# A weight pipeline with a deeper split ring (six slots, was four) and fewer raw units (twelve, was sixteen)

## The chip, the cores and the metric

The kernel runs on one core of one Trainium2 chip. The metric is device time in microseconds (us) for one execution; lower is better. The time before is the median of three runs.

## The reference

One layer of a hybrid encoder over 256 positions of width 2048: an input projection, a long convolution and a gating unit, an output projection, and then a mixture of 16 experts in 4 groups. Each position goes to one group and to two of its four experts. What matters here is the last part:

```
grp = argmax(softmax(h @ w_rg + b_rg))             # one of 4 groups
le  = (h @ w_re[grp] + b_re[grp]);  top 2 of 4, softmax, times the group's probability -> comb
act = silu(h @ w_gate[e]) * (h @ w_up[e])          # w_gate, w_up: 2048 x 512 for each expert e
out = sum over e of (act * comb[e]) @ w_down[e]    # w_down: 512 x 2048
x   = x + out, then a final RMSNorm
```

All of it is float32. Sixteen experts of three 4 MB matrices are read: 201 MB.

## The kernel before

The kernel multiplies float32 with a fast format. Each operand is split in a high part (`hi`, rounded to the format) and a low part (`lo`, the rest), and hi*hi, lo*hi and hi*lo are summed in PSUM.

The weights come in *units* of 256 x 512 floats (512 KB, 4 KB in each partition). One unit goes through four queues, each in its own fixed order:

- SyncE issues the transfer into a *raw* slot (`load_m`, line 303), `RAW_M` = 16 slots in all. It waits until the unit that held the slot is done with, and then goes on to the next unit in order, so a transfer that waits holds up all later ones.
- ScalarE writes the high part into a slot of the *split ring* (`splits_m`, line 438), `SPLIT` = 4 slots in all. It waits for the landing and for TensorE to be done with the unit that held the ring slot (`unit_done`).
- VectorE writes the low part, raw minus high (line 820), and with it frees the raw slot (`lo_done`).
- TensorE multiplies (lines 1866, 1868, 1871) and counts `unit_done`.

An expert group has 96 units: for expert e, 8 of `w_gate` and 8 of `w_up` from unit `GATE_AT[e]` = 0, 16, 40, 64 on, and 8 of `w_down` from unit 32, 56, 80, 88 on. The four groups (called g0 to g3 here; "g1 u13" is unit 13 of g1) run one after another in one stream of units, without a break. `KINDS = [3, 2, 3, 2]`: in g0 and g2 a unit has 6 matmuls with 128 rows. In g1 and g3 the group's positions fit in 64 rows, both parts of the activations lie side by side in 128, and a unit has 4 matmuls.

In g1 and g3 one unit in each block of 8 (`WHOLE = [5]`: units 5, 13, 21, 29, 45, 53, 69 and 77 of the group) isn't split: TensorE multiplies it as it is (line 1860). Such a unit has no place in the split ring. Its raw slot is free only when TensorE has done with it, and the transfer that is to take the slot waits for that:

```
if u - RAW_M in whole_units(p):
    sp.wait_ge(unit_done, 8 * i8 + (u - RAW_M + 1))
else:
    sp.wait_ge(lo_done, split_count(i8, p, u - RAW_M))
```

All other work of the stage is hung into the same streams as *hooks*: "after unit u, do this". On ScalarE and VectorE the unit is the one they have just split, on TensorE the one it has just multiplied. Hooks that the change and the prediction touch:

- `scatter_last(s)`, s = 0 to 7, on TensorE after unit s + 3 of the next group: moves the group's result back to its positions (lines 1841, 1842). From s = 2 on it waits for `scatter_add(s - 2)`.
- `scatter_add(s)` on VectorE after unit s + 7: adds that to the residual (line 1326).
- `y_evac(q)`, q = 0 to 3, on ScalarE and then on VectorE (lines 672, 1319) after unit 93, 95 and units 1 and 2 of the next group (written 97, 98): takes the finished output out of PSUM. `y_evac(3)` waits for TensorE to be done with unit 95.
- `silu`, `gate_evac`, `silu_folded`, `act_first_half`, `product_folded`, `act_second_half`, `act_split_hi` and `act_split_lo` 11 to 15 units behind `GATE_AT[e]`, `up_evac` and `product` 19 behind it: the steps between the products with `w_gate`, `w_up` and `w_down`.
- `gather_next(q)` on TensorE after units 81, 84, 87, 90 (lines 1827), and its evacuation four units later on the other two: brings in the next group's positions.
- `perm_evac` on ScalarE after unit 19, which waits for a transpose that TensorE does after unit 15.

Of the kernel before, what the change touches and what calls it, by code (L numbers as in the profile page):

```python
# [33 lines left out]
P = 128  # L34
# [16 lines left out]
CONSTS = 10  # L51
UK = 2
RAW, SPLIT = 8, 4
RAW_M = 16
MAGIC = 1.5 * 2.0 ** 23
PI_HI = 6.28125
PI_LO = 2.0 * math.pi - PI_HI
# [43 lines left out]
def split_of(p, u):  # L101

    return u - sum(1 for n in whole_units(p) if n < u)


def slot_user(p, u):

    k = split_of(p, u) - SPLIT
    if k < 0:
        return k  # L110
    return next(w for w in range(u) if w not in whole_units(p) and split_of(p, w) == k)


def build(nc, x, w_in, w_hy_out, w_sg_out, w_out, w_gate, w_up, w_down, b_in, filt_w3, hy_skip,
# [4 lines left out]
    with ctx:  # L119
# [6 lines left out]
        def region(name, words, *layouts):  # L126

            made = []
            for layout in layouts:
                with ExitStack() as sub:  # L130
                    made.append([sub.enter_context(nc.sbuf_tensor(n, s, d)) for n, s, d in layout])
            sb(name, [P, words])
            return made
# [6 lines left out]
            "region_m", CT * L,  # L140
            [("mid_lo", [P, CT * L], F32R)],
            [("x_whole", [P, UK * max(len(WHOLE), 1), HALF], F32)])
        (feat_hi, feat_lo), (raw_more,) = region(
            "region_f", 2 * KD * L,
            [("feat_hi", [P, KD * L], F32R), ("feat_lo", [P, KD * L], F32R)],
            [("raw_more", [P, RAW_M - RAW, UK, N], F32)])
        (dft_f, dft_i, dec, w3s, hp_skip, odd), (lng, lnb, sgw), filt_mem, (gl_row, act_hi, act_lo) = region(
            "region_t", 8 * N,
            [("dft_f", [P, 2, L], F32), ("dft_i", [P, 4, P], F32), ("dec", [P, 2, N], F32), ("w3s", [P, N], F32),
# [81 lines left out]
        def slot_m(u):  # L231

            s = u % RAW_M
            return raw[:, s] if s < RAW else raw_more[:, s - RAW]

        def sp_units(i):

# [179 lines left out]
        def _(act):  # L417
# [14 lines left out]
            def splits_m(i8, i, p, lo_, hi_, hooks={}):  # L432

                for u in range(lo_, hi_):
                    if u not in whole_units(p):
                        act.wait_ge(ld[u % RAW_M], loaded_m(i, u))
                        act.wait_ge(unit_done, 8 * i8 + (slot_user(p, u) + 1))
                        nc.scalar.activation(w_hi[:, split_of(p, u) % SPLIT], slot_m(u), ACT.Copy).then_inc(hi_done, 1)  # L438
                    for f in hooks.get(u, ()):
                        f()  # L440

# [245 lines left out]
            def group(i8, i, p, first, last):  # L687
# [54 lines left out]
                                         ACT.Copy).then_inc(S["act_hi_s"], 1)  # L742

                if kind == 2:
                    hooks = {11: [lambda: gate_evac(0)], 19: [perm_evac]}
                    for e in range(1, PER):
                        hooks[GATE_AT[e] + 12] = [lambda e=e: silu_folded(e - 1), lambda e=e: gate_evac(e)]
                        hooks[GATE_AT[e] + 14] = [lambda e=e: act_first_half(e - 1)]
                    hooks[87] = [lambda: silu_folded(PER - 1)]
                    hooks[88] = [lambda: act_first_half(PER - 1)]  # L750
                    for e in range(PER):
                        hooks.setdefault(GATE_AT[e] + 19, []).append(lambda e=e: up_evac(e))
                else:
                    hooks = {11: [lambda: silu(0)], 19: [perm_evac]}
                    for e in range(1, PER):
                        hooks[GATE_AT[e] + 11] = [lambda e=e: act_split_hi(e - 1), lambda e=e: silu(e)]
                    hooks[87] = [lambda: act_split_hi(PER - 1)]
                if first and static_le(i, 0):
                    hooks[7] = [route_exp]
# [40 lines left out]
        def _(dve):  # L800
# [13 lines left out]
            def splits_m(i8, p, lo_, hi_, hooks={}):  # L814

                for u in range(lo_, hi_):
                    if u not in whole_units(p):
                        dve.wait_ge(hi_done, split_count(i8, p, u))
                        s = split_of(p, u) % SPLIT
                        V.tensor_tensor(w_lo[:, s], slot_m(u), w_hi[:, s], ALU.subtract).then_inc(lo_done, 1)  # L820
                    for f in hooks.get(u, ()):
                        f()

# [546 lines left out]
            def group(i8, i, p, first, last):  # L1370
# [42 lines left out]
                             38: [order_experts], 46: [order_caps], 52: [order_general]}  # L1413
                if kind == 3:
                    for e in range(PER):
                        hooks.setdefault(GATE_AT[e] + 19, []).append(lambda e=e: product(e))
                if kind == 2:
                    for e in range(1, PER):
                        hooks.setdefault(GATE_AT[e] + 13, []).append(lambda e=e: product_folded(e - 1))
                        hooks.setdefault(GATE_AT[e] + 15, []).append(lambda e=e: act_second_half(e - 1))  # L1420
                    hooks[87] = [lambda: product_folded(PER - 1)]
                    hooks[88] = [lambda: act_second_half(PER - 1)]
                else:
                    for e in range(1, PER):
                        hooks.setdefault(GATE_AT[e] + 11, []).append(lambda e=e: act_split_lo(e - 1))
                    hooks[87] = [lambda: act_split_lo(PER - 1)]
                if not first:
                    for s in range(8):
                        hooks.setdefault(s + 7, []).append(lambda s=s: scatter_add(i - 1, s, 2 + s % 2))
                if last:  # L1430
                    splits_m(i8, p, SPLIT, 96, {u: fs for u, fs in hooks.items() if u < 92})
                    for q, after in enumerate(((0, 1), (), (2, 3), (4, 5, 6, 7))):
# [46 lines left out]
        def _(pe):  # L1479
# [366 lines left out]
            def group(i8, i, p, first, last):  # L1846
# [5 lines left out]
                def products(u0, n, hi, lo, dst, start, stop, k0=0):  # L1852

                    for u in range(u0, u0 + n):
                        ks = [(j, k0 + UK * (u - u0) + j) for j in range(UK)]
                        opens, closes = start and u == u0, stop and u == u0 + n - 1
                        if u in whole_units(p):
                            pe.wait_ge(ld[u % RAW_M], loaded_m(i, u))
                            for j, k in ks:
                                last = mm(bank[0:HALF, dst], x_whole[:, k - UK * WHOLE[0]], slot_m(u)[:, j],  # L1860
                                          start=False, stop=False)
                        else:
                            s = split_of(p, u) % SPLIT
                            pe.wait_ge(hi_done, split_count(i8, p, u))
                            for j, k in ks:
                                mm(bank[:, dst], hi[:, k], w_hi[:, s, j], start=opens and j == 0, stop=False)  # L1866
                                if kind == 3:
                                    mm(bank[:, dst], lo[:, k], w_hi[:, s, j], start=False, stop=False)  # L1868
                            pe.wait_ge(lo_done, split_count(i8, p, u))
                            for j, k in ks:  # L1870
                                last = mm(bank[:, dst], hi[:, k], w_lo[:, s, j], start=False,  # L1871
                                          stop=closes and j == UK - 1)
                        last.then_inc(unit_done, 1)
                        for f in hooks.get(u, ()):
                            f()
# [204 lines left out]
```

## Time and profile before

| | us |
|---|---|
| median of 3 runs (1233.68 to 1233.8) | 1233.74 |
| time of the profiled execution | 1233.74 |
| its span in the profile | 1231.9 |
| the expert stage in the span (first unit of g0 to the last product) | about 682 to 1217 |
| TensorE busy | 1200.1 |
| VectorE busy | 933.2 |
| ScalarE busy | 722.6 |

Between the span and the time lie 1.8 us of start and end, which the change doesn't touch. The times of the rows are counted from the start of the span. TensorE's granted clock is at its higher level (2.4 GHz) through the stage. In the rows SyncE's queue is written SPq; a landing is when a transfer's last bytes were signalled.

### The profile page before, as it was taken

The numbers are of one execution on the slowest core, as the hardware profiler recorded it, in microseconds if no ns is written. First come the engines' busy times: TensorE is split into PE (matmuls) and PEld (weight loads), VectorE is DVE, ScalarE is ACT, GpSimd is POOL, SyncE is SP. The second block draws the span as 40 slices with busy tenths as digits, with TensorE's granted clock in tenths as the row PEclk, the third lists the DMA queues.
The fourth block names the chain that finished last, engine by engine and source line by source line (L and its number), as shares of the span: only waits on it lengthen the run. The fifth ranks groups of instructions, "written<-read, shape, count | busy, mean of one in ns | idle before, by whom it ended". The sixth has DMA issues, their size and how long they took to land.

```text
span 1231.9 us, 15766 instructions
## 1 busy us (share of the span) xinstructions
PE 1200.1 (97%) x5430; PEld 947.7 (77%) x5430; DVE 933.2 (76%) x1050; ACT 722.6 (59%) x826; POOL 5.6 (0%) x10
## 2 busy tenths in 40 slices
PE   7999999999999999999999999999999999999994
PEld 6788888768778788888888888886668788876663
DVE  4656766668867865556555899978999999798996
ACT  4654455443244244444444777776888677677885
POOL 0000000000000000000000000000000000000000
PEclk9999999999999999999999999999999999999997
DMA  9686656654454466677654999989999999989993
GB/s 328 195 284 185 191 174 183 200 174 147 146 162 154 135 206 196 198 258 240 195 177 137 349 387 387 390 274 345 402 402 386 386 386 387 380 284 378 401 395 115
DMA packets 153613, 329.54 MB, mean 267 GB/s; under 512 B 11484, under 2 KB 12221, under 8 KB 153026
## 3 DMA queue, kind: packets, MB, share of 16 engines
q1 hardware_dynamic: 148320, 319.85, 74.5%
q10 hardware_dynamic: 5218, 8.74, 2.1%
q8 instruction: 40, 0.66, 0.2%
q14 instruction: 35, 0.29, 0.1%
HBM read 326.46 MB, written 2.10 MB: 267 GB/s over the span
## 4 chain that ended last, share of the span: by engine, by line
PE 91%; DVE 7%; ACT 1%; issue 0%; DMA 0%; DVEq 0%; ACTq 0%
PE bank L1493 15%; PE bank L1494 15%; PE bank L1500 15%; PE bank L1871 12%; PE bank L1866 12%; PE bank L1868 7%; DVE w_lo L820 4%; PE bank L1619 2%; PE bank L1860 2%; PE bank L1827 2%; PE bank L1637 1%; PE bank L1910 1%; PE bank L1611 1%; DVE x_tok L1326 1%; DVE y_lo L1319 1%; ACT w_hi L438 1%
## 5 line engine op out<-in xcount | busy, mean ns | idle before, releaser
L809 DVE TENSOR_TENSOR w_lo<-raw,w_hi 128x1024 fp32r<-128x1024 f32 x212 | 257.2, 1223 | 178.7 <-ACT w_hi L424 176.7
L424 ACT ACTIVATE w_hi<-raw 128x1024 fp32r<-128x1024 f32 x212 | 223.4, 1058 | 256.6 <-PE bank L1500 256.3
L1493 PE MATMUL bank<-w_hi,feat_hi 128*128 128x512 f32 x632 | 254.5, 403 | 2.5 <-ACT w_hi L424 2.5
L1494 PE MATMUL bank<-w_hi,feat_lo 128*128 128x512 f32 x632 | 247.2, 391 | 0.0
L820 DVE TENSOR_TENSOR w_lo<-raw_more,w_hi 128x1024 fp32r<-128x1024 f32 x184 | 219.9, 1222 | 18.4 <-ACT w_hi L438 11.7
L820 DVE TENSOR_TENSOR w_lo<-raw,w_hi 128x1024 fp32r<-128x1024 f32 x180 | 214.1, 1222 | 20.2 <-ACT w_hi L438 13.5
L438 ACT ACTIVATE w_hi<-raw_more 128x1024 fp32r<-128x1024 f32 x184 | 190.5, 1056 | 55.8 <-PE bank L1871 54.5
L438 ACT ACTIVATE w_hi<-raw 128x1024 fp32r<-128x1024 f32 x180 | 186.1, 1056 | 47.5 <-PE bank L1871 46.7
L1866 PE MATMUL bank<-w_hi,mid_hi 128*128 128x512 f32 x480 | 172.7, 398 | 0.0
L1500 PE MATMUL bank<-w_lo,feat_hi 128*128 128x512 f32 x632 | 170.0, 391 | 0.0
L1871 PE MATMUL bank<-w_lo,mid_hi 128*128 128x512 f32 x480 | 151.7, 397 | 0.4 <-DVE w_lo L820 0.3
L1493 PEld LDWEIGHTS bank<-w_hi,feat_hi 128*128 128x128 f32 x632 | 119.2, 189 | 30.0 <-issue 3.6
L1494 PEld LDWEIGHTS bank<-w_hi,feat_lo 128*128 128x128 f32 x632 | 119.3, 189 | 26.6 <-issue 2.9
L1500 PEld LDWEIGHTS bank<-w_lo,feat_hi 128*128 128x128 f32 x632 | 119.2, 189 | 25.2
L1866 PEld LDWEIGHTS bank<-w_hi,mid_hi 128*128 128x128 f32 x480 | 88.5, 188 | 29.2 <-ACT w_hi L438 11.4
L1871 PEld LDWEIGHTS bank<-w_lo,mid_hi 128*128 128x128 f32 x480 | 87.9, 188 | 27.9 <-DVE w_lo L820 10.3
L1868 PE MATMUL bank<-w_hi,mid_lo 128*128 128x512 f32 x256 | 99.8, 390 | 0.0
L1866 PE MATMUL bank<-w_hi,act_hi 128*128 128x512 f32 x256 | 92.1, 401 | 0.6 <-DVE act_hi L1395 0.6
L1871 PE MATMUL bank<-w_lo,act_hi 128*128 128x512 f32 x256 | 81.7, 400 | 0.3 <-DVE w_lo L820 0.3
L1871 PEld LDWEIGHTS bank<-w_lo,act_hi 128*128 128x128 f32 x256 | 47.0, 189 | 16.2 <-DVE w_lo L820 7.2
L1866 PEld LDWEIGHTS bank<-w_hi,act_hi 128*128 128x128 f32 x256 | 48.1, 190 | 10.8 <-DVE act_hi L1395 1.0
L1868 PEld LDWEIGHTS bank<-w_hi,mid_lo 128*128 128x128 f32 x256 | 48.1, 188 | 9.8
(258 smaller groups left out, 1174.3 us busy)
## 6 DMA issues: line engine op xcount, KB each, us to landing
raw<-in_w_in SPq DMA_DIRECT2D x144, 512.0 KB, 4.4
raw<-in_w_gate SPq DMA_DIRECT2D x96, 512.0 KB, 8.6
raw_more<-in_w_up SPq DMA_DIRECT2D x96, 512.0 KB, 7.2
raw<-in_w_down SPq DMA_DIRECT2D x64, 512.0 KB, 9.1
raw_more<-in_w_down SPq DMA_DIRECT2D x64, 512.0 KB, 10.4
raw<-in_w_out SPq DMA_DIRECT2D x32, 512.0 KB, 4.4
raw_more<-in_w_gate SPq DMA_DIRECT2D x32, 512.0 KB, 9.3
raw<-in_w_up SPq DMA_DIRECT2D x32, 512.0 KB, 10.2
```

The costliest lines, as they stand in the source:

```text
L424: nc.scalar.activation(w_hi[:, u % SPLIT], raw[:, u % RAW], ACT.Copy).then_inc(hi_done, 1)
L438: nc.scalar.activation(w_hi[:, split_of(p, u) % SPLIT], slot_m(u), ACT.Copy).then_inc(hi_done, 1)
L809: V.tensor_tensor(w_lo[:, u % SPLIT], slot(u), w_hi[:, u % SPLIT], ALU.subtract).then_inc(lo_done, 1)
L820: V.tensor_tensor(w_lo[:, s], slot_m(u), w_hi[:, s], ALU.subtract).then_inc(lo_done, 1)
L1493: mm(acc[b], hi[:, k, cols], w_hi[:, s, j], start=first and j == 0, stop=False)
L1494: mm(acc[b], lo[:, k, cols], w_hi[:, s, j], start=False, stop=False)
L1500: last = mm(acc[b], hi[:, k, cols], w_lo[:, s, j], start=False, stop=final and j == UK - 1)
L1619: last = mm(bank[:, 4 + 2 * f + b], dft_f[:, b, f * P:(f + 1) * P], rhs[b], start=True, stop=True)
L1827: last = mm(bank[:, dst, kk * CAP:kk * CAP + n], wide_t[:, b, chunk(k, kind)], perm[:, b, 0:n], start=b == 0, stop=b == TB - 1)
L1866: mm(bank[:, dst], hi[:, k], w_hi[:, s, j], start=opens and j == 0, stop=False)
L1868: mm(bank[:, dst], lo[:, k], w_hi[:, s, j], start=False, stop=False)
L1871: last = mm(bank[:, dst], hi[:, k], w_lo[:, s, j], start=False, stop=closes and j == UK - 1)
```

## The change

The memory is dealt out anew: 12 raw slots of 4 KB and 6 ring slots of 8 KB in each partition, where there were 16 and 4. The two new ring slots lie where the last four raw slots lay. ScalarE may now be 6 split units ahead of TensorE, and SyncE 12 units ahead of VectorE. Hooks of ScalarE and VectorE are put later: those 11 behind `GATE_AT[e]` to 13, those 12 to 15 by one unit (first expert's from 11 to 13), those at 19 to 21 but for the last expert, and `scatter_add(s)` from unit s + 7 to s + 9. The hooks at units 87, 88, 93 to 98, `perm_evac` at 19 and the evacuations of the gather stay, and so does all of TensorE's order.

```diff
-RAW_M = 16
+RAW_M, RING = 12, 6
@@ def slot_user(p, u):
-    k = split_of(p, u) - SPLIT
+    k = split_of(p, u) - RING
@@ region_f
-            [("raw_more", [P, RAW_M - RAW, UK, N], F32)])
+            [("raw_more", [P, RAW_M - RAW, UK, N], F32), ("w_hi_more", [P, RING - SPLIT, UK, N], F32R),
+             ("w_lo_more", [P, RING - SPLIT, UK, N], F32R)])
+        def ring(p, u):
+
+            s = (96 * p - AHEAD[p] + split_of(p, u)) % RING
+            if s < SPLIT:
+                return w_hi[:, s], w_lo[:, s]
+            return w_hi_more[:, s - SPLIT], w_lo_more[:, s - SPLIT]
@@ ScalarE, splits_m
-                        act.wait_ge(unit_done, 8 * i8 + (slot_user(p, u) + 1))
-                        nc.scalar.activation(w_hi[:, split_of(p, u) % SPLIT], slot_m(u), ACT.Copy).then_inc(hi_done, 1)
+                        act.wait_ge(unit_done, 8 * i8 + (0 if p == 0 and u < RING else slot_user(p, u) + 1))
+                        nc.scalar.activation(ring(p, u)[0], slot_m(u), ACT.Copy).then_inc(hi_done, 1)
@@ ScalarE, hooks of a group
-                    hooks = {11: [lambda: gate_evac(0)], 19: [perm_evac]}
+                    hooks = {13: [lambda: gate_evac(0)], 19: [perm_evac]}
                     for e in range(1, PER):
-                        hooks[GATE_AT[e] + 12] = [lambda e=e: silu_folded(e - 1), lambda e=e: gate_evac(e)]
-                        hooks[GATE_AT[e] + 14] = [lambda e=e: act_first_half(e - 1)]
+                        hooks[GATE_AT[e] + 13] = [lambda e=e: silu_folded(e - 1), lambda e=e: gate_evac(e)]
+                        hooks[GATE_AT[e] + 15] = [lambda e=e: act_first_half(e - 1)]
...
-                        hooks.setdefault(GATE_AT[e] + 19, []).append(lambda e=e: up_evac(e))
+                        hooks.setdefault(GATE_AT[e] + (19 if e == PER - 1 else 21), []).append(lambda e=e: up_evac(e))
...
-                    hooks = {11: [lambda: silu(0)], 19: [perm_evac]}
+                    hooks = {13: [lambda: silu(0)], 19: [perm_evac]}
                     for e in range(1, PER):
-                        hooks[GATE_AT[e] + 11] = [lambda e=e: act_split_hi(e - 1), lambda e=e: silu(e)]
+                        hooks[GATE_AT[e] + 13] = [lambda e=e: act_split_hi(e - 1), lambda e=e: silu(e)]
@@ VectorE, splits_m
-                        s = split_of(p, u) % SPLIT
-                        V.tensor_tensor(w_lo[:, s], slot_m(u), w_hi[:, s], ALU.subtract).then_inc(lo_done, 1)
+                        to_hi, to_lo = ring(p, u)
+                        V.tensor_tensor(to_lo, slot_m(u), to_hi, ALU.subtract).then_inc(lo_done, 1)
@@ VectorE, hooks of a group
-                        hooks.setdefault(GATE_AT[e] + 19, []).append(lambda e=e: product(e))
+                        hooks.setdefault(GATE_AT[e] + (19 if e == PER - 1 else 21), []).append(lambda e=e: product(e))
...
-                        hooks.setdefault(GATE_AT[e] + 13, []).append(lambda e=e: product_folded(e - 1))
-                        hooks.setdefault(GATE_AT[e] + 15, []).append(lambda e=e: act_second_half(e - 1))
+                        hooks.setdefault(GATE_AT[e] + 14, []).append(lambda e=e: product_folded(e - 1))
+                        hooks.setdefault(GATE_AT[e] + 16, []).append(lambda e=e: act_second_half(e - 1))
...
-                        hooks.setdefault(GATE_AT[e] + 11, []).append(lambda e=e: act_split_lo(e - 1))
+                        hooks.setdefault(GATE_AT[e] + 13, []).append(lambda e=e: act_split_lo(e - 1))
...
-                        hooks.setdefault(s + 7, []).append(lambda s=s: scatter_add(i - 1, s, 2 + s % 2))
+                        hooks.setdefault(s + 9, []).append(lambda s=s: scatter_add(i - 1, s, 2 + s % 2))
@@ TensorE, products
-                            s = split_of(p, u) % SPLIT
+                            from_hi, from_lo = ring(p, u)
```

The waits of `load_m` keep their form; with `RAW_M` = 12 they name the unit 12 back.

## Rows read from the trace of the kernel before

**Rows 1.** The page: rate of the transfers in 40 slices of the span.

```profile
GB/s 328 195 284 185 191 174 183 200 174 147 146 162 154 135 206 196 198 258 240 195 177 137 349 387 387 390 274 345 402 402 386 386 386 387 380 284 378 401 395 115
```

**Rows 2.** Stretches: us, busy of five engines (instructions), PEclk, DMA share, GB/s.

```profile
806.00:824.00 18.00, 18.00 (x97) 15.42 (x96) 13.93 (x16) 13.42 (x20) 0.00 (x0) 1.00 0.74 249
...
866.00:885.00 19.00, 19.00 (x76) 12.13 (x74) 18.55 (x17) 16.72 (x18) 0.00 (x0) 1.00 1.03 406
...
918.00:1068.00 150.00, 149.11 (x708) 122.84 (x708) 139.92 (x137) 116.78 (x124) 0.00 (x0) 1.00 1.05 387
1069.00:1122.00 53.00, 52.49 (x238) 38.90 (x237) 44.25 (x48) 37.19 (x46) 0.00 (x0) 1.00 0.87 313
```

**Rows 3.** The waits in g1 (824.6 to 946): us in total, times, longest.

```profile
DVE w_lo L820 <- ACT w_hi L438: 8.9, 11, 1.5
PEld bank L1871 <- DVE w_lo L820: 8.0, 20, 0.8
```

**Rows 4.** ScalarE in order of time (start, us, idle before): g3 u95, its last.

```profile
1206.53 1.06 ACT L438 ACTIVATE w_hi<-raw_more 128x1024 fp32r<-128x1024 f32 x1 [0.33 <-DMA raw_more<-in_w_down]
```

**Rows 5.** VectorE in order of time: g3 u93 to u95.

```profile
1205.52 3.49 DVE L820 TENSOR_TENSOR w_lo<-raw_more,w_hi 128x1024 fp32r<-128x1024 f32 x3
```

**Rows 6.** SyncE's issue of g1 u29 (start, us), and what it took to land.

```profile
845.33 0.33 SPq L303 DMA_DIRECT2D raw_more<-in_w_up  x1
...
DMA to landing us min/median/max: 3.5/3.5/3.5
```

**Rows 7.** TensorE in order of time: g1 u13, which isn't split.

```profile
843.37 1.93 PE L1860 MATMUL bank<-raw_more,x_whole 128*64 128x512 f32 x4
```

**Rows 8.** SyncE's issue of g1 u33, and its landing.

```profile
847.19 0.42 SPq L303 DMA_DIRECT2D raw<-in_w_down  x1
...
DMA to landing us min/median/max: 7.8/7.8/7.8
```

**Rows 9.** SyncE's issue of g1 u68, and its landing.

```profile
889.65 0.33 SPq L303 DMA_DIRECT2D raw<-in_w_gate  x1
...
DMA to landing us min/median/max: 12.5/12.5/12.5
```

**Rows 10.** VectorE on g1 u68.

```profile
906.83 1.22 DVE L820 TENSOR_TENSOR w_lo<-raw,w_hi 128x1024 fp32r<-128x1024 f32 x1
```

**Rows 11.** TensorE in g1: the start of u69, and the gather right after u81.

```profile
908.77 1.93 PE L1860 MATMUL bank<-raw,x_whole 128*64 128x512 f32 x4
...
925.17 1.95 PE L1827 MATMUL bank<-perm,wide 128*128 128x128 f32 x16
```

**Rows 12.** SyncE's issue of g1 u81, and its landing.

```profile
904.67 1.16 SPq L303 DMA_DIRECT2D raw<-in_w_down  x1
...
DMA to landing us min/median/max: 14.3/14.3/14.3
```

**Rows 13.** SyncE's issue of g3 u29, and its landing.

```profile
1114.01 0.33 SPq L303 DMA_DIRECT2D raw_more<-in_w_up  x1
...
DMA to landing us min/median/max: 4.0/4.0/4.0
```

**Rows 14.** SyncE's issue of g3 u33, and its landing.

```profile
1115.87 0.57 SPq L303 DMA_DIRECT2D raw<-in_w_down  x1
...
DMA to landing us min/median/max: 8.1/8.1/8.1
```

**Rows 15.** ScalarE from g0 to g1: `y_evac(3)`, right after g1 u2.

```profile
824.88 0.60 ACT L672 ACTIVATE y_hi<-bank 128x512 fp32r<-128x512 f32 x1 [0.17 <-PE bank L1871]
```

**Rows 16.** VectorE: u92, u93 of g1; units 3 to 7 of g2; its `scatter_add(0)`.

```profile
940.13 2.36 DVE L820 TENSOR_TENSOR w_lo<-raw_more,w_hi 128x1024 fp32r<-128x1024 f32 x2 [0.45 <-ACT w_hi L438]
...
951.08 5.76 DVE L820 TENSOR_TENSOR w_lo<-raw,w_hi 128x1024 fp32r<-128x1024 f32 x5
956.75 0.69 DVE L1326 TENSOR_TENSOR x_tok<-bank,x_tok 128x512 f32<-128x512 f32 x1
```

**Rows 17.** TensorE in g2: `scatter_last(2)`.

```profile
957.58 0.47 PE L1841 MATMUL bank<-y_hi,perm_t 128*128 128x512 f32 x1 [0.84 <-DVE x_tok L1326]
```

More of the change, by code:

```diff
@@ L142, in build @@
             [("x_whole", [P, UK * max(len(WHOLE), 1), HALF], F32)])
-        (feat_hi, feat_lo), (raw_more,) = region(
+        (feat_hi, feat_lo), (raw_more, w_hi_more, w_lo_more) = region(
             "region_f", 2 * KD * L,
             [("feat_hi", [P, KD * L], F32R), ("feat_lo", [P, KD * L], F32R)],
-            [("raw_more", [P, RAW_M - RAW, UK, N], F32)])
+            [("raw_more", [P, RAW_M - RAW, UK, N], F32), ("w_hi_more", [P, RING - SPLIT, UK, N], F32R),
+             ("w_lo_more", [P, RING - SPLIT, UK, N], F32R)])
         (dft_f, dft_i, dec, w3s, hp_skip, odd), (lng, lnb, sgw), filt_mem, (gl_row, act_hi, act_lo) = region(
@@ L1862, in products @@
                         else:
-                            s = split_of(p, u) % SPLIT
+                            from_hi, from_lo = ring(p, u)
                             pe.wait_ge(hi_done, split_count(i8, p, u))
                             for j, k in ks:
-                                mm(bank[:, dst], hi[:, k], w_hi[:, s, j], start=opens and j == 0, stop=False)
+                                mm(bank[:, dst], hi[:, k], from_hi[:, j], start=opens and j == 0, stop=False)
                                 if kind == 3:
-                                    mm(bank[:, dst], lo[:, k], w_hi[:, s, j], start=False, stop=False)
+                                    mm(bank[:, dst], lo[:, k], from_hi[:, j], start=False, stop=False)
                             pe.wait_ge(lo_done, split_count(i8, p, u))
                             for j, k in ks:
-                                last = mm(bank[:, dst], hi[:, k], w_lo[:, s, j], start=False,
+                                last = mm(bank[:, dst], hi[:, k], from_lo[:, j], start=False,
                                           stop=closes and j == UK - 1)
```

## The prediction

> **What bounds the kernel now.** I read the page first. TensorE is busy nearly all the time, but the rate of the transfers is flat at 386 to 402 GB/s over most slices of the expert stage [rows 1]: two resources are close to full there, and the question is which of them ends a stretch. So I cut the stage into stretches [rows 2]. Between 866 and 885 (g1, weights of gate and up) the transfer engines are busy throughout at 406 GB/s, from 918 to 1068 (the end of g1 and most of g2) at 387. A unit of 524,288 bytes then costs 1.29 and 1.355 us. Only around the starts of g1 and g3 (806 to 824: 249 GB/s; 1069 to 1122: 313) do the transfers pause: the raw slots are full, since TensorE spends time on gather and scatter and uses up no units.
>
> Who is slower depends on the group. In g0 and g2 TensorE takes about 1.36 us for the 6 matmuls of a unit, as much as a transfer. In g1 and g3 it takes two thirds of that, 0.91, a split on VectorE 1.13 (5.67 us from the start of u3 to the add behind u7, for five [rows 16]), a transfer 1.29 to 1.355. So g1 and g3 live on the lead that SyncE has built up, and it shrinks to the end of the group. In g1 VectorE sits idle for 8.9 us behind ScalarE, which has no free ring slot, and TensorE then waits 8.0 us for VectorE [rows 3]; this is what a deeper ring could take up. In g3 the lead is used up entirely: ScalarE waits for the landing of u95 [rows 4], with VectorE right behind it [rows 5]. The end of the kernel hangs on the last landing.
>
> **The change, part by part.**
>
> *The lead at units that aren't split.* The raw slot of such a unit is free when TensorE is done with it. TensorE ends g1 u13 at about 845.3 [rows 7], and in this moment SyncE issues u29, 16 units on, which lands 3.5 us later, at 848.8 [rows 6]; the units behind it in the queue follow. u33 lands at 855.0 [rows 8]. With 12 slots it is u25 that waits for u13. It lands at 848.8, and u26 to u33 can't follow faster than the engines deliver: 6 x 1.29 + 2 x 1.355 = 10.4 us, so u33 lands at 859.2, 4.2 us later than now. The deeper ring doesn't give this back, as these units are not in it: four units of lead are lost, not the two that 12 + 6 against 16 + 4 would suggest. From u33 on there is no pause to the end of g1 and far into g2, so all these landings are later by as much.
>
> *The adds of the scatter.* `scatter_add(s)` moves behind two more splits, and TensorE's `scatter_last(s + 2)` waits for it at the same place of its own stream. That is free only if VectorE is two units further ahead by then. It isn't: ScalarE does `y_evac(3)` after unit 2 of the new group, and already now it waits there for TensorE to finish the old one [rows 15]. The deeper ring can't pass that hook. In g2 VectorE is without a gap from 940.13 (idle 0.45 before) to the first add at 956.75, and TensorE waits 0.84 us for that add [rows 16, 17]. So the add comes 2 x 1.13 - 0.45 = 1.8 us later, and TensorE with it: +1.8 us in g2. (Bounds: 0, if VectorE were two units ahead after all; 2.3 with nothing gained in front.) In g1 and g3 u13 isn't split, so the late adds are only one split later: 1.13 - 0.45 = 0.7 us, which TensorE's units of 0.91 between two scatters round up; I take +1.0 at the end of u13 in each (bounds 0 and 1.8).
>
> *The other hooks.* The activation steps move by as many units as the ring is deeper, or by one. Most of their users on TensorE come two units or more after them, and the work on VectorE is the same: I cost them at nothing, as VectorE's splits are waited for there anyhow. The tightest is `act_second_half` behind the very unit (16 behind each gate) with which TensorE begins its product. Without the cover it costs no more than an add of 0.69 us [rows 16] three times a group, 2.1 us in g1 and in g3. The new ring slots cost no time by themselves, and g0, with no unsplit unit and as fast a transfer as TensorE needs, keeps its pace.
>
> *The sum.* In g1, u13 ends 1.0 later, and the landings from u33 on are 4.2 + 1.0 = 5.2 late. u68 landed at 889.65 + 12.5 = 902.15 [rows 9]; now 907.35. ScalarE's 1.06 [rows 4] and VectorE's 1.22 [rows 10] follow, the low part is there at 909.7, and TensorE, with two matmuls left (0.5), is at u69 at 910.2, where it was at 908.77 [rows 11]: +1.4. u81 landed at 918.97 [rows 12], now 924.2; the same steps end it at 927.0 and not at 925.17 [rows 11]: +1.8. Whatever the deeper ring wins inside g1 is cut off by this landing. Then +1.8 for the adds in g2, whose landings have room: +3.6. In g3 +1.0: u13 ends 4.6 late. u25 is issued there, at 1114.01 + 4.6 = 1118.6, lands 4.0 later [rows 13] at 1122.6, and u33 10.4 later at 1133.0; it landed at 1123.97 [rows 14]: 9.0 us late. From there the transfers run without a pause to u95. VectorE ends u95 at 1209.01 [rows 5], of which 0.2 are not the landing's (1206.53 + 1.06 + 1.22 = 1208.8), so the end is 8.8 us later. The profiled execution's time was 1233.74 (span 1231.9), as is the median of the runs: 1242.5 us.
>
> The Trainium skill, "DMA: Bandwidth & Descriptors", section Specifications, puts the ceiling of the transfer fabric at 435 GB/s; by that a unit takes an estimated 1.205 us, and the landings would catch up with most of the loss. This trace shows 406 at most over a full stretch of one kind of unit, and I take its rows; the other outcome is a rival below.
>
> **The rivals.**
>
> *Adds free, lead lost.* VectorE is ahead enough that no add is waited for. Then in g1 landings are 4.2 late, u81 ends +0.8; g2 -0.4; g3 landings 0.4 + 4.4 late, less the 0.2: +4.6, 1238.3. The gapless VectorE speaks against it [rows 16].
>
> *The ring pays the lead back.* Two units further ahead are worth 2 x 1.13 = 2.3 us at the start of g1 and of g3, and 0.8 at the scatter of g2 [rows 17]. Then u13 of g1 ends 2.3 early, landings are 1.9 late, u81 ends 1.5 early; -2.3 after g2, -4.6 at g3 u13; there the lead costs 4.4, and the end comes at -0.4: 1233.3, no change. For it speaks VectorE's idle time in g1 [rows 3], against it the hook that ScalarE can't pass [rows 15]. The Trainium skill ("Perfetto Trace Analysis", Optimization Strategy) takes a gap that repeats on an engine for a possible sign of too few buffers; the idle time of VectorE in g1 is of that kind.
>
> *Faster: the transfers have more rate in them.* From u33 to u95 of g3 they now take (1206.53 - 1123.97) / 62 = 1.33 us each. With 7% more than 406 GB/s it would be 1.205: the 62 units save 7.7 us, and as many in g1 lift its lateness of 5.2. Then VectorE decides in g1, where the ring takes up some 3.4 of its 8.9 idle us; u13 of g3 ends -3.4 + 3.8 (the adds) = 0.4 late, the last landing comes 0.4 + 4.4 - 7.7 = -2.9: 1230.8. It decides from about 1.21 us a unit on. The rate that stays at 386 or 387 slice after slice [rows 1] speaks against it.
>
> *Worse.* The tight hooks cost their 2.1 us in g1, and the adds their upper bounds: 1247 or above.
>
> **How the numbers follow.** Forecast 0.70; adds free 0.10; ring pays back 0.11; faster 0.06; worse 0.03. A measurement of this kernel tells about 0.2% (2.5 us) from no change. Slower by more than that are the forecast, adds free and worse, 0.83; within it 0.11; faster 0.06. The range goes from 1235.0 to 1246.5: below it lie the payback and the faster case, above it the worse one, 0.20 together; inside lie the bounds of the adds (0, and 0.8 + 0.5 + 0.8 more than taken) and the cover of the tight hooks. The predicted time is that of the forecast, 1242.5.
>
> **What the profile after would show.** Right: SyncE issues u25 and not u29 when u13 ends in g1 and g3, and g1 u33 lands 14 us after u13's end, not 10; ScalarE waits for landings already in g1, and at the end of g3 for many units; TensorE waits 2 to 3 us for VectorE's first add in g2. Wrong: no wait for a transfer in g1 (the lead was enough), a first add in g2 that nobody waits for (adds free), landings closer than 1.25 us (faster), or TensorE at g3 u13 earlier than now (payback).
>
> What would make it wrong most easily is the time of u13: each us by which TensorE ends it sooner or later in g3 moves the end by the same.

## The result and the profile after

| | us |
|---|---|
| before, median of the runs beside it | 1233.77 |
| after, median of 4 runs (1246.59 to 1248.26) | 1246.97 |
| ratio after to before, 95% interval | 1.0108, 1.0095 to 1.0122 |
| forecast | 1242.5 (1235.0 to 1246.5) |

Slower, as forecast, but by 13.2 us and not by 8.8: just outside the range. The span of the profiled execution is 1245.0. One of the four executions of e2 below took 1720.29 us at a mean granted clock of 0.655 and is left out of its numbers.

The page again, the rate in 40 slices. Against [rows 1] the dips at the starts of g1 and g3 begin a slice earlier (332 where 390 stood, 288 where 380 stood), and there is a new one in g2 (360 where 386 stood):

```profile
GB/s 330 188 295 175 198 174 166 214 155 145 143 185 143 143 212 195 198 257 247 187 177 161 329 386 386 332 303 350 401 399 386 360 388 386 288 336 352 401 396 120
```

**Where the lead goes.** TensorE's u13 of g1, and SyncE's issue of u25 with its landing (first column the start, second the duration, both in us):

```profile
844.41 1.93 PE L1868 MATMUL bank<-raw,x_whole 128*64 128x512 f32 x4
```

```profile
846.37 0.33 SPq L311 DMA_DIRECT2D raw<-in_w_up  x1
...
DMA to landing us min/median/max: 3.7/3.7/3.7
```

u13 ends at 846.34 (before 845.30 [rows 7]: +1.04), and the unit issued in that moment is u25, not u29 [rows 6]. u33:

```profile
855.09 0.38 SPq L311 DMA_DIRECT2D raw_more<-in_w_down  x1
...
DMA to landing us min/median/max: 6.5/6.5/6.5
```

It lands at 861.6, 15.3 us after u13's end, where it was 9.7 [rows 7, 8]. The forecast had 14. (From u36 on the landings settle at 5.5 us late.) In g3 u25 is issued at u13's end too:

```profile
1122.66 0.33 SPq L311 DMA_DIRECT2D raw<-in_w_up  x1
...
DMA to landing us min/median/max: 3.5/3.5/3.5
```

**The adds in g2.** VectorE: units 8 and 9 of g2 and the first add. Then TensorE: `scatter_last(2)` and the matmuls of u6. Then stretches, with the granted clock as a share of 2.4 GHz behind the five engines.

```profile
959.72 2.36 DVE L828 TENSOR_TENSOR w_lo<-raw_more,w_hi 128x1024 fp32r<-128x1024 f32 x2
962.00 0.69 DVE L1334 TENSOR_TENSOR x_tok<-bank,x_tok 128x512 f32<-128x512 f32 x1
```

```profile
962.83 0.47 PE L1849 MATMUL bank<-y_hi,perm_t 128*128 128x512 f32 x1 [3.06 <-DVE x_tok L1334]
963.14 0.39 PE L1850 MATMUL bank<-y_lo,perm_t 128*128 128x512 f32 x1
963.37 0.55 PE L1874 MATMUL bank<-w_hi_more,mid_hi 128*128 128x512 f32 x1
963.72 0.63 PE L1876 MATMUL bank<-w_hi_more,mid_lo 128*128 128x512 f32 x1
964.14 0.63 PE L1874 MATMUL bank<-w_hi_more,mid_hi 128*128 128x512 f32 x1
```

```profile
955.00:959.00 4.00, 4.00 (x19) 3.13 (x18) 4.00 (x5) 4.00 (x5) 0.00 (x0) 1.00 1.05 387
...
964.00:965.00 1.00, 1.00 (x4) 0.71 (x3) 1.00 (x2) 0.00 (x0) 0.00 (x0) 0.50 1.04 383
965.00:966.00 1.00, 1.00 (x4) 0.81 (x3) 1.00 (x2) 0.00 (x0) 0.00 (x0) 0.50 1.07 393
966.00:967.00 1.00, 1.00 (x4) 0.78 (x3) 0.15 (x1) 0.85 (x1) 0.00 (x0) 0.57 1.06 389
967.00:968.00 1.00, 1.00 (x6) 0.81 (x5) 0.76 (x1) 0.21 (x1) 0.00 (x0) 1.00 1.03 379
```

There are two prices here. The first is the wait: 3.06 us where it was 0.84 [rows 17]. The second stands behind it, and the forecast didn't have it: the matmuls start 0.43 us apart and not 0.23, the granted clock is 0.50, which is 1.2 GHz, and is back at 2.4 GHz by 967. The same happens in g1 and in g3, each behind a wait of 1.91 us:

```profile
834.00:835.00 1.00, 1.00 (x3) 0.76 (x3) 1.00 (x3) 0.00 (x0) 0.00 (x0) 0.50 1.02 397
...
1111.00:1112.00 1.00, 1.00 (x4) 0.72 (x4) 1.00 (x2) 0.00 (x0) 0.00 (x0) 0.50 1.01 401
```

The trace of the kernel before already shows such a place, in the last units of g3, where TensorE waits 3.27 us for VectorE after u92. So the clock isn't at its higher level through the whole stage, as was said ahead of the prediction:

```profile
1209.66 0.50 PE L1841 MATMUL bank<-y_hi,perm_t 128*128 128x512 f32 x1 [3.27 <-DVE y_lo L1319]
```

```profile
1211.00:1213.00 2.00, 2.00 (x6) 1.51 (x6) 1.74 (x4) 1.45 (x4) 0.00 (x0) 0.50 0.00 0
```

**The end.** ScalarE's last units of g3, which answer to [rows 4]: each of these waits for its landing.

```profile
1217.03 1.06 ACT L446 ACTIVATE w_hi_more<-raw_more 128x1024 fp32r<-128x1024 f32 x1 [0.30 <-DMA raw_more<-in_w_down]
1218.32 1.06 ACT L446 ACTIVATE w_hi<-raw_more 128x1024 fp32r<-128x1024 f32 x1 [0.23 <-DMA raw_more<-in_w_down]
1219.68 1.06 ACT L446 ACTIVATE w_hi<-raw_more 128x1024 fp32r<-128x1024 f32 x1 [0.30 <-DMA raw_more<-in_w_down]
```

u95 is split from 1219.68 instead of 1206.53: +13.15 us, as much as the whole loss.

**The loss by places.** All columns are times against the same event of the kernel before (TensorE's last matmul of a unit, or a landing), in us, from the traces of after and of the experiments. "adds" is what a group's start gains or loses up to u13 (g1, g3) or over the whole group (g2); "lead" is how much later the landings (at u56) are than u13 is; the last three columns and "g1 end" add up to the end's shift.

| kernel | end of g0 | adds g1 | lead g1 | g1 end | adds g2 | adds g3 | lead g3 |
|---|---|---|---|---|---|---|---|
| forecast | 0 | +1.0 | 4.2 | +1.8 | +1.8 | +1.0 | 4.4 |
| after | -0.7 | +1.7 | 4.7 | +3.5 | +3.4 | +1.7 | 4.5 |
| e1 adds back | +0.7 | -0.5 | 5.4 | +3.4 | -0.4 | -0.5 | 5.5 |
| e2 hooks back | -0.4 | +1.7 | 5.2 | +4.5 | +3.4 | +1.9 | 4.8 |
| e3 both back | -0.6 | -0.5 | 4.6 | +1.5 | -0.5 | -0.5 | 4.4 |
| e4 raw 12 alone | +0.7 | 0 | 4.6 | +3.1 | 0 | 0 | 5.0 |
| e5 filler | -0.3 | +1.1 | 5.0 | +3.6 | +1.7 | +1.1 | 4.6 |
| e11 = e3, combg earlier | +0.7 | -0.5 | 4.6 | +1.4 | -0.5 | -0.5 | 4.4 |

For after 3.5 + 3.4 + 1.7 + 4.5 = 13.1. Each row is one execution, and it can lie off its kernel's median: that of e1 took 1241.9 us (median 1240.01), that of e3 1238.87 (median 1240.72). Two columns wander from one execution to the next: the end of g0 between -0.7 and +0.8, the lead by about 1 us. Kernels that are closer than that are not told apart by these columns alone. For the end of g0 the traces show where most of it comes from. In e1, e4, e8, e11 and e12 the granted clock was 0.50 during the gather ahead of g0, and its 32 matmuls took some 1.6 us longer than in the others (e1 here; 3.84 us before and in e3):

```profile
678.12 5.46 PE L1813 MATMUL bank<-perm,wide 128*128 128x128 f32 x32 [0.76 <-DVE perm L1214]
```

### The profile page after: what moved, and what is told of

Its sections match the earlier page's. It is cut to its first block, busy times and chain, and to the rows that moved or that the text cites. A ratio compares the mean times of both kernels' runs of the same rounds, so it can differ in the third digit from the quotient of the medians.

```text
span 1245.0 us, 15766 instructions
## 1 busy us (share of the span) xinstructions
PE 1201.0 (96%) x5430; PEld 951.8 (76%) x5430; DVE 935.0 (75%) x1050; ACT 725.1 (58%) x826; POOL 5.6 (0%) x10
## 4 chain that ended last, share of the span: by engine, by line
PE 84%; DMA 5%; DVE 5%; SPq 2%; ACT 1%; issue 1%; DVEq 0%; ACTq 0%
PE bank L1501 15%; PE bank L1502 15%; PE bank L1508 15%; PE bank L1874 10%; PE bank L1879 10%; PE bank L1876 7%; DVE w_lo L828 2%; PE bank L1627 2%; SPq L311 2%; DMA raw_more<-in_w_gate 2%; PE bank L1835 2%; PE bank L1868 1%; PE bank L1645 1%; DVE w_lo_more L828 1%; PE bank L1619 1%; DMA raw<-in_w_up 1%
## 5 line engine op out<-in xcount | busy, mean ns | idle before, releaser
L828 DVE TENSOR_TENSOR w_lo<-raw_more,w_hi 128x1024 fp32r<-128x1024 f32 x88 | 106.1, 1223 | 13.6 <-ACT w_hi L446 9.7
L828 DVE TENSOR_TENSOR w_lo_more<-raw,w_hi_more 128x1024 fp32r<-128x1024 f32 x88 | 106.3, 1223 | 8.9 <-ACT w_hi_more L446 5.2
L1874 PE MATMUL bank<-w_hi,mid_hi 128*128 128x512 f32 x312 | 112.6, 400 | 0.0
L446 ACT ACTIVATE w_hi_more<-raw 128x1024 fp32r<-128x1024 f32 x88 | 91.9, 1058 | 25.2 <-PE bank L1879 19.3
L446 ACT ACTIVATE w_hi<-raw_more 128x1024 fp32r<-128x1024 f32 x88 | 91.2, 1057 | 17.1 <-PE bank L1879 8.9
L1879 PE MATMUL bank<-w_lo,mid_hi 128*128 128x512 f32 x312 | 98.3, 396 | 0.5
L1874 PEld LDWEIGHTS bank<-w_hi,mid_hi 128*128 128x128 f32 x312 | 57.9, 189 | 18.7 <-ACT w_hi_more L446 4.1
L1879 PEld LDWEIGHTS bank<-w_lo,mid_hi 128*128 128x128 f32 x312 | 57.6, 189 | 17.1 <-DVE w_lo L828 5.0
L1876 PE MATMUL bank<-w_hi,mid_lo 128*128 128x512 f32 x164 | 63.9, 390 | 0.0
L1874 PE MATMUL bank<-w_hi_more,mid_hi 128*128 128x512 f32 x168 | 61.9, 406 | 0.0
```

Of the source, the lines that this page charges most:

```text
L446: nc.scalar.activation(ring(p, u)[0], slot_m(u), ACT.Copy).then_inc(hi_done, 1)
L828: V.tensor_tensor(to_lo, slot_m(u), to_hi, ALU.subtract).then_inc(lo_done, 1)
L1874: mm(bank[:, dst], hi[:, k], from_hi[:, j], start=opens and j == 0, stop=False)
L1876: mm(bank[:, dst], lo[:, k], from_hi[:, j], start=False, stop=False)
L1879: last = mm(bank[:, dst], hi[:, k], from_lo[:, j], start=False, stop=closes and j == UK - 1)
```

## The experiments

Theory A: the adds cost more than their place in the queue, through the clock; theory B: the rest of the miss lies in the activation hooks. The first four shared a chip (before: 1233.67).

**e1: the adds back.**

```diff
-                        hooks.setdefault(s + 9, []).append(lambda s=s: scatter_add(i - 1, s, 2 + s % 2))
+                        hooks.setdefault(s + 7, []).append(lambda s=s: scatter_add(i - 1, s, 2 + s % 2))
```

> The changed kernel with scatter_add(s) back after unit s + 7; the rest of the change stays. Theory A (the adds cost more than their place in the queue: TensorE's pause before scatter_last(2) is followed by a stretch at half the granted clock, in g1, g2 and g3): with no long pause TensorE's clock stays at its higher level, g1 u13 ends 0.7 us earlier than in the kernel before instead of 1.0 later, g1 ends 1.8 late and not 3.5, g2 adds nothing instead of 3.4, g3 u13 is 1.8 late, the last landing 1.8 + 4.5 = 6.3 late: 1240.1 us. Theory B (adds as forecast, the rest of the miss lies in the tight hooks): the adds give back 1.0 + 1.8 + 1.0 = 3.8: 1243.2 us.

Measured 1240.01 (ratio 1.0049, 1.0032 to 1.0066). The adds alone are worth 7.0 us of the 13.2; B's 3.8 is out. By the table, all three groups give theirs back (g2: 3.8). A's time was met (1240.1), but not its other steps: in the trace g1 ended 3.4 late and not 1.8, after a g0 that ended 0.7 late, and the lead cost 5.5 and not 4.5. Both make that execution longer, and it is the slowest of the four (1241.9, the others 1239.31 to 1240.11), so that the median meets A's figure is partly luck.

**e2: the activation steps of g1 and g3 back.**

```diff
-                        hooks[GATE_AT[e] + 13] = [lambda e=e: silu_folded(e - 1), lambda e=e: gate_evac(e)]
-                        hooks[GATE_AT[e] + 15] = [lambda e=e: act_first_half(e - 1)]
+                        hooks[GATE_AT[e] + 12] = [lambda e=e: silu_folded(e - 1), lambda e=e: gate_evac(e)]
+                        hooks[GATE_AT[e] + 14] = [lambda e=e: act_first_half(e - 1)]
-                        hooks.setdefault(GATE_AT[e] + 14, []).append(lambda e=e: product_folded(e - 1))
-                        hooks.setdefault(GATE_AT[e] + 16, []).append(lambda e=e: act_second_half(e - 1))
+                        hooks.setdefault(GATE_AT[e] + 13, []).append(lambda e=e: product_folded(e - 1))
+                        hooks.setdefault(GATE_AT[e] + 15, []).append(lambda e=e: act_second_half(e - 1))
```

> The changed kernel with the four activation steps of g1 and g3 (silu_folded with gate_evac, product_folded, act_first_half, act_second_half) back by one unit to 12, 13, 14, 15 behind each gate; the adds stay late. Theory A: TensorE's steps of 1.3 us at u56 and u80 of g1 and g3 go, but only the one at g1 u80 (1.4 us), which is behind the last landing-bound stretch of g1, reaches the end: 1246.97 - 1.4 = 1245.6 us. Theory B (hooks hold the miss of 4.4 us): 1242.5. Nothing changes at u80 if the step there isn't the hook's: 1247.0.

Measured 1249.0 (1248.38 to 1249.39, 3 runs; ratio 1.0125, 1.0105 to 1.0145). No gain, so both theories missed; nearest is the third figure (1247.0), though its reason isn't true either. In the changed kernel TensorE does wait for the late `act_second_half` ahead of u80 (line 1403):

```profile
926.20 0.61 PE L1843 MATMUL bank<-comb,perm 128*128 128x4 f32 x4 [1.13 <-DVE act_hi L1403]
```

With the hooks back this step goes (0.1 us left at u80), and 1.5 us of lateness come back within u81 to u87. Something else there passes the late landings on.

**e3: both back** (the two edits together).

> The changed kernel with both undone: adds at s + 7 and the activation steps of g1 and g3 at 12 to 15; memory (12 raw slots, 6 ring slots) and the other hooks stay. Theory A: g1 ends 0.4 late, g2 adds nothing, g3 u13 is 0.4 late, then the lead of 4.5: +4.9, 1238.7 us. If ring slots in the other memory, or anything else, cost something by themselves, it stays here: above 1240.

Measured 1240.72 (1238.87 to 1241.22; ratio 1.0058, 1.0041 to 1.0075), no better than e1. Its g1 shows what came in place of the hook. `combg_copy` on VectorE, after its split of u84, takes the next group's `comb` out of PSUM; TensorE's last `act_transpose` (after u82) waits for it. These are the transposes (u82 ended at about 928.1), and VectorE with u84 and the copy:

```profile
929.27 1.08 PE L1918 MATMUL bank<-ones,sil 128*128 128x64 f32 x8 [1.03 <-issue]
```

```profile
927.76 1.23 DVE L828 TENSOR_TENSOR w_lo_more<-raw,w_hi_more 128x1024 fp32r<-128x1024 f32 x1 [0.30 <-ACT w_hi_more L446]
928.91 0.15 DVE L1341 COPY combg<-bank 128x4 f32<-128x4 f32 x1
```

The releaser is given as "issue" but the time fits the copy (its end 929.06), which is queued behind VectorE's split of u84, and so behind that unit's landing. TensorE asks for it after u82, two units ahead of the split that it stands behind.

**e4: twelve raw slots alone**, in the kernel before.

```diff
-RAW_M = 16
+RAW_M = 12
```

> The kernel before with one edit: 12 raw slots (was 16), ring of four, all hooks where they were. The lead alone. If four units of lead are lost because the slot of the unsplit u13 gates u25 and not u29: landings of g3 from u33 on 4.5 + 0.8 late, 1239.1 us. If a raw slot less is worth no more than its own transfer at places where nothing else waits (two units in g3): 1236.4. If the lead was enough: 1233.8.

Measured 1241.91 (1240.46 to 1243.6; ratio 1.0069, 1.0052 to 1.0086): 8.2 us, more than expected. In the trace the lead costs 4.6 in g1 and 5.0 in g3, as the four units say; but g1 then ends 3.1 late, not 0.8: u82 ends 1.9 late and u83 3.1, the step of the same place. What the deeper ring (with the other late hooks) pays back is the difference of e4 and e3: 1.2 us in the medians, with intervals that overlap, so it isn't told apart from nothing.

**e5: the clock.** The changed kernel with TensorE kept busy ahead of the first awaited add; results thrown away. It shared a chip with e6 to e8 (before 1233.78).

```diff
+                    if s == 2:
+                        for _ in range(8):
+                            mm(bank[:, 4], perm_t[:, 0:P], y_hi[:, 0:N], start=True, stop=True)
                     if s >= 2:
                         pe.wait_ge(S["sc_add"], 8 * i + s - 9)
```

> The changed kernel with eight 128x512 matmuls (8 x 0.23 = 1.8 us, results thrown away) on TensorE right before scatter_last(2) waits for the first add, where TensorE otherwise pauses 1.9 us in g1 and 3.1 us in g2. Theory A (the half granted clock behind the pause is a price of its own): the clock stays at its higher level, g2 saves the 1.6 us between u6's first matmul and u7, g1 and g3 some 0.5 each: 1244.4 us. Theory B (the clock's stretch is covered by the wait for the next adds anyhow): 1247.0. More than 1247.5 if the added matmuls themselves are on the path.

Measured 1245.25 (1244.18 to 1247.26; ratio 1.0094, 1.0077 to 1.0111). TensorE, and the same stretch as above:

```profile
959.74 1.98 PE L1940 MATMUL bank<-y_hi,perm_t 128*128 128x512 f32 x8
962.91 0.50 PE L1849 MATMUL bank<-y_hi,perm_t 128*128 128x512 f32 x1 [1.19 <-DVE x_tok L1334]
...
963.47 0.40 PE L1874 MATMUL bank<-w_hi_more,mid_hi 128*128 128x512 f32 x1
963.71 0.39 PE L1876 MATMUL bank<-w_hi_more,mid_lo 128*128 128x512 f32 x1
```

```profile
963.00:967.00 4.00, 4.00 (x18) 3.27 (x19) 4.00 (x5) 1.09 (x2) 0.00 (x0) 1.00 1.05 386
```

The wait ends at nearly the same moment (962.91, was 962.83), but the clock stays at 1.00, and g2 costs 1.7 and not 3.4. That is the price of the clock in g2, and what is left is what the forecast gave the adds (1.8). In g1 and g3 it is 0.6 each. The medians lie 1.7 apart; the intervals of the two ratios overlap, so the split rests on the traces. The mean granted clocks of the single runs agree with it: 0.991 or 0.992 in all four of the changed kernel, 0.995 in three of e5; the fourth, at 0.992, is also its slowest (1247.26, the others 1244.18 to 1245.37).

**e6: the scatters later on TensorE too.** The changed kernel with

```diff
-                        hooks[s + 3] = [lambda s=s: scatter_last(s)]
+                        hooks[s + (3 if s < 2 else 5)] = [lambda s=s: scatter_last(s)]
```

> The changed kernel with TensorE's scatter_last(s), s = 2 to 7, two units later too (after unit s + 5), so that each stands to its scatter_add(s - 2) as before. Theory A (the adds cost only because TensorE asks for them where VectorE isn't yet): no pause at u5, no half clock, end as with the adds back (e1): 1240 us. Rival: the wait moves on to the transpose behind u15, which asks for the last add, two splits later than before: 3.4 us more in g2 alone, 1243 to 1246.

Measured 1239.2 (1237.98 to 1240.76; ratio 1.0044, 1.0027 to 1.0061). This is theory A, and the rival (1243 to 1246) is out. The late adds are free once their reader is as late: g2 gains 0.8 against the kernel before.

**e7: u13 split like the rest**, on top of e1.

```diff
-NATIVE = [[GATE_AT[e] + 8 * h + u for e in range(PER) for h in range(2) for u in WHOLE] if kind == 2 else []
+NATIVE = [[GATE_AT[e] + 8 * h + u for e in range(PER) for h in range(2) for u in WHOLE
+           if GATE_AT[e] + 8 * h + u != 13] if kind == 2 else []
```

> The kernel of e1 (the change with the adds back at s + 7) with u13 of g1 and g3 split like the rest, so that u25 waits for VectorE's low part of u13 and not for TensorE's end of it, about 6 us earlier. Theory A (the lead is lost at the slot of the unsplit unit): u33 then waits only for the unsplit u21 (TensorE ends it at about 854) and lands 3.1 us earlier than in e1, the landings of g1 2.3 late and not 5.4, g3's 2.4 behind u13 and not 5.5; g1 ends 0.3 late: 1236.5 us. Rival (twelve slots are too few wherever a unit isn't split; VectorE's extra 1.13 us comes on top): 1240 to 1241.

Measured 1240.57 (1238.4 to 1242.31; ratio 1.0047, 1.0031 to 1.0064): no gain over e1, the rival's time. u25 did land 2.3 us earlier than in e1, of which 1.1 is the end of g0. But look at TensorE's u21, the next unsplit unit, and at the issue of u33, 12 units on:

```profile
850.92 1.93 PE L1869 MATMUL bank<-raw_more,x_whole 128*64 128x512 f32 x4
```

```profile
852.88 0.38 SPq L312 DMA_DIRECT2D raw_more<-in_w_down  x1
...
DMA to landing us min/median/max: 7.5/7.5/7.5
```

u33 leaves at u21's end, 1.4 us earlier than in e1, takes 7.5 us to land and not 6.5, and lands at 860.4, 0.3 us earlier; against the end of g0 that is 0.8 later. What u25 had won is lost again, part of it at u21's slot and part of it in a slower transfer (last section).

**e9: u21 split as well** (the same edit with 13 and 21), in a later lot with e10 to e12 (before 1233.8).

> The kernel of e7 with u21 of g1 and g3 split as well: u33 then waits for VectorE's low part of u21 and not for TensorE's end of it. In e7 u25 and u29 landed 2.3 and 2.2 us earlier than in the changed kernel's family before it (e1), and u33, which waits for the unsplit u21, gave this back. Theory A (each unsplit unit's slot takes lead away in turn): u33 lands 2 to 3 us earlier than in e7, the landings stay so, end 1237.5 us. Rival (twelve slots are too few for VectorE's distance too, and two more splits a group cost VectorE 2.3 us): 1240 to 1241.

Measured 1237.75 (1236.29 to 1238.45, 6 runs; ratio 1.0029, 1.0017 to 1.0042). u33 of g1 is issued at 851.41 and lands at 859.2, 1.2 us earlier than in e7 (2 to 3 were expected), with an end of g0 that agrees with e7's to 0.04 us; at u56 the landings of g1 are 2.0 us earlier. Against e7 2.8 us are back in the medians and against e1 2.3, although VectorE has two more units to split in each of g1 and g3. The intervals of the ratios overlap, so here too the traces carry it: it is at the slots of the unsplit units that the lead goes, one after another.

**e11: combg_copy one unit earlier**, on top of e3.

```diff
-                hooks.setdefault(84, []).append(lambda: combg_copy(i + 1))
+                hooks.setdefault(83, []).append(lambda: combg_copy(i + 1))
```

> The kernel of e3 with VectorE's combg_copy after unit 83 and not 84. In e3 TensorE waits behind u82 of g1 (transposes start at 929.27, 1.2 us after u82's end) for this copy, which stands behind VectorE's split of u84 and so behind that unit's landing. If this is where g1 turns the late landings into a late end: g1 ends 1.2 us earlier than in e3 against its own landings, 1239.5 us. If the next thing in the queue is as late: 1240.7.

Measured 1238.9 (1238.29 to 1239.61; ratio 1.0043, 1.0027 to 1.006). The copy, and the transposes on TensorE:

```profile
928.57 0.15 DVE L1341 COPY combg<-bank 128x4 f32<-128x4 f32 x1
```

```profile
928.82 0.62 PE L1879 MATMUL bank<-w_lo,act_hi 128*128 128x512 f32 x2
929.28 1.00 PE L1918 MATMUL bank<-ones,sil 128*128 128x64 f32 x8
```

The transposes follow u82 without a gap. g1 ends 1.4 late behind landings that are 4.6 late at u83: 3.2 us of room, where e3 (1.5 behind 3.4) and after (3.5 behind 5.5) have 2.0. The room is 2.0 in all nine traces that have twelve raw slots and the copy behind u84 (after, e1 to e7, e9). In the medians e11 is 1.8 us faster than e3, with intervals that overlap.

**e8, e12, e10: the kernel before, changed.** e8 has the edit of e6 with s + 4, e12 the same with s + 5; e10 is e8 with u13 split (and the ring slot counted over the groups, `(split_of(p, u) - AHEAD[p]) % SPLIT`).

> The kernel before with TensorE's scatter_last(s), s = 2 to 7, one unit later (s + 4), nothing else. If TensorE's short waits for the adds (0.84 us in g2, 0.2 to 0.4 in g1 and g3) are on the path of g3 u13, whose end starts the last landings: 1232.5 us. If the wait moves on to the next unit: 1233.7.

> The kernel before with scatter_last(s), s = 2 to 7, two units later on TensorE (s + 5; e8 had s + 4, 1231.3 us). If e8 left short waits at the scatters: 1230.9. If the last add now comes too late for the transpose behind u15: 1232.

> The kernel of e8 (the one before, scatters one unit later on TensorE) with u13 of g1 and g3 split: u29 waits for VectorE and not for TensorE. The end of e8 still hangs on the last landing of g3. If these landings come 1 to 2 us earlier, and TensorE, 1.0 us shorter in each of g1 and g3, can follow: 1230.0 us. If VectorE's extra split (1.13 us) ends u95 instead: 1231.3 to 1232.4.

| | us | ratio to before |
|---|---|---|
| e8, s + 4 | 1231.28 (10 runs) | 0.9981, 0.9972 to 0.9991 |
| e12, s + 5 | 1230.11 (7 runs) | 0.9969, 0.9958 to 0.9981 |
| e10, e8 with u13 split | 1232.59 (10 runs) | 0.9990, 0.9980 to 1.0000 |

e12 beats both kernels, by 3.7 and 16.9 us. It moves no memory and no add, only TensorE's question for it. Both came in under the first of their expected times, e8 by 1.2 us and e12 by 0.8. TensorE in g2: the end of u5, the start of u6, the end of u7, and `scatter_last(2)`, with no wait, where [rows 17] had 0.84 us:

```profile
955.24 0.62 PE L1871 MATMUL bank<-w_lo,mid_hi 128*128 128x512 f32 x2
955.70 0.39 PE L1866 MATMUL bank<-w_hi,mid_hi 128*128 128x512 f32 x1
...
957.96 0.62 PE L1871 MATMUL bank<-w_lo,mid_hi 128*128 128x512 f32 x2
958.42 0.39 PE L1841 MATMUL bank<-y_hi,perm_t 128*128 128x512 f32 x1
```

u13 of g3 ends 3.4 us earlier, and the last landing comes 3.7 earlier. In e10 the landings come earlier too (2.2), but the end doesn't follow: the time is 0.2 above the range of the rival with VectorE's extra split. Its trace shows two losses against e8. From u13 to u19 of g3 TensorE falls from 0.8 us ahead of e8 to 0.6 behind; its weight loads wait there for VectorE's low parts, as that rival has it. And 1.3 are lost in the last three units, where in this execution the granted clock stays at 0.50 for longer (e10, then e8):

```profile
1208.00:1214.00 6.00, 5.95 (x14) 4.68 (x15) 3.88 (x6) 2.04 (x5) 0.00 (x0) 0.50 0.00 0
```

```profile
1208.00:1214.00 6.00, 6.00 (x21) 4.80 (x20) 5.12 (x8) 1.97 (x6) 0.00 (x0) 0.72 0.00 0
```

## Why the prediction missed, step by step

- **Which resource ends the kernel: right.** The last landing of g3 does, and it is 13.15 us late, as u95's split is.
- **The lead at unsplit units: right, in place and size.** u25 waits for u13 in g1 and g3, and the lead costs 4.7 and 4.5 us where 4.2 and 4.4 were forecast. e4 shows it alone (4.6, 5.0), e7 and e9 that it hangs on these slots. The rival "adds free, lead lost" (1238.3) names the state of e1, e3 and e6, which came at 1239.2 to 1240.7.
- **The adds in g2: failed in size,** +3.4 and not +1.8. The wait itself grew by 2.2 us (0.84 to 3.06), the upper bound of 2.3, and 0.5 was gained ahead of it, so 1.7 of the 1.8 stands. What was missing is the clock behind the pause: 1.7 us (e5). The bounds had priced only the wait and no change in TensorE's rate after it, though the trace of before has one behind the wait of 3.27 us shown above.
- **The adds in g1 and g3: mis-sized the same way,** +1.7 and not +1.0. u13 of g1 ended 1.04 late in all, but against a g0 that ended 0.7 early; against that, and in g3, it is 1.7, of which the clock is 0.6 (e5). That u13 of g1 came where the forecast had it is luck.
- **The end of g1: failed.** +3.5 and not +1.8. The landings were 5.5 late (forecast 5.2), but the sum took u81 as the last place that passes them on and put the rest of g1 at nothing, and that was wrong. u81 itself has 3.2 us of room where the hooks are back or never moved (e2, e3, e4), near the 3.4 of the sum; but the transposes after u82 have 2.0. e3 and e11 show the place, the copy behind VectorE's u84; e11 widens the room to 3.2.
- **The other hooks at nothing: right for the time, wrong in the trace.** TensorE waits for `act_second_half` ahead of u56 and u80 of g1, 0.98 and 1.13 us, and is 1.3 and 1.4 later for it, 2.7 in the group where the bound was 2.1. But the last of it lies under the same late landings: with the hooks back (e2, e3) no time is gained, since the copy at u84 passes on as much. In the changed kernel either of the two is enough to end g1 that late, and only with both out of the way (e11) is there more room; the copy moved with the hooks left late wasn't tried.
- **The ring: pays back little.** 0.5 us ahead of the adds in g2, 1.5 us at u42 of g1 and g3, cut off later by the landings. With the adds and hooks back (e3) TensorE has gained 2.5 us between the start of the group and u43, in g1 and in g3, where e4 has gained nothing, and the late landings take that too; 1.2 us are left between the medians of e4 and e3. (The 8.0 us of [rows 3] were waits of the weight loads, which run beside the matmuls.) The rival "pays the lead back" needed 2.3 at u13 twice.
- **Transfers with more rate: no.** ScalarE waits for each landing to the end, and landings keep 1.3 us apart. (The highest rate over a full stretch of before is 408 GB/s, at 1134 to 1153, and not 406; it changes nothing.)

The miss of 4.4 us against the sum is thus 1.7 (end of g1) + 1.6 (g2, the clock) + 0.7 (g3, mostly the clock), the rest small. The range ended at 1246.5: above the forecast it had room for the bounds of the adds (2.1), which held no clock, and for about as much at the hooks, but none for the end of g1. The rival "worse" (1247 or above) is nearest in time, by luck: its adds at their bounds hold no clock, and undoing its hooks won nothing (e2).

## What to carry to other kernels

A deeper buffer paid for by another one is to be judged at the slots that are freed last, here those of the units that TensorE uses unsplit: count from which unit the gated transfer now starts. A wait on TensorE can have a second price, the clock behind it: look in the trace of before what followed its longest waits. Moving the reader of a result behind work that doesn't need it (e12) removed the wait without touching its producer. To find how late a stream may be, look for the small step that is queued behind it (a 0.15 us copy) and not only for the big ones; and when two such places have the same room, undoing one shows nothing.

## What the runs showed of the hardware

- After TensorE had been idle 1.9 us (g1, g3) and 3.1 us (g2) the granted clock was 0.50 within 1 us of its start, and at 1.00 again from 838, 1114 and 967 on; six 128x512 matmuls of a unit then took 2.5 us and not 1.4. With eight matmuls in the pause and 1.2 us of idle time left (e5) the clock stayed at 1.00, as it did behind the hook's wait of 1.13 us. In the kernel before it was 0.50 behind the wait of 3.27 us near the end. The length of the pause alone doesn't settle it: ahead of g0 the same short waits (0.60 and 0.76 us in e1, 0.60 and 0.77 in e3) were followed by 0.50 in e1 and by 1.00 in e3. What decides wasn't tried.
- In e7 u33 landed 4.2 us after u32 though it had been issued 3.3 us before u32 landed. The transfer engines moved 266 GB/s there at a busy share of 0.90:

```profile
856.00:858.00 2.00, 2.00 (x13) 1.75 (x13) 2.00 (x2) 1.33 (x3) 0.00 (x0) 1.00 0.90 266
```

  Why they were slow behind a pause of SyncE stays open; it is of the size of the 1 us by which the lead differs between kernels of the same waits.
